# Routing per tile, earlier loads, expert weights refilled by halves, and identity transposes on TensorE in one encoder layer

## The chip, the cores and the metric

One NeuronCore of a Trainium2 chip runs the whole program. The engines are TensorE (PE; its weight loads are shown as PEld), VectorE (DVE), ScalarE (ACT), GpSimd (POOL) and SyncE (SP); SP, ACT and POOL also issue DMAs. The metric is the device time of one execution in microseconds, lower is better. Three runs of the kernel before took 1513.46, 1514.21 and 1515.96 us, median 1514.21 us.

## The reference

One layer, 1024 tokens of width 1024, all in float32:

```python
h = layer_norm(x, ln_in_g, ln_in_b)
mix = hybrid_mixer(h, ...)             # 8-head latent attention and 8-head windowed attention, then @ w_o
h = layer_norm(ALPHA * h + mix, ...)
xat = memory_cross_attention(h, mem, w_mq, w_mk, w_mv, w_mo)   # 256 memory tokens, 4 heads
h = layer_norm(ALPHA * h + xat, ...)
ffn = hierarchical_moe(h, ...)
h = layer_norm(ALPHA * h + ffn, ...)

def hierarchical_moe(h, w_group, b_group, w_expert, b_expert, w_gate_up, w_down):
    # best of 4 groups by h @ w_group + b_group; in it the best 2 of 8 experts by h @ w_expert + b_expert
    # gate = group probability * the expert's share among the two
    # every expert: (silu(x @ gate) * (x @ up)) @ w_down for the tokens that chose it (2048 rows in all)
    # out = for each token the sum of its two rows, each times its gate
```

Each of the 32 experts has 4.19 MB of gate-and-up weights and 2.10 MB of down weights.

## The kernel before

The 1024 tokens are 8 tiles of 128. Each engine runs its own list of instructions, written out by hand; semaphores join them.

**Start.** SP loads memory, `w_mk`, the first tile of x, `w_mv`, three more tiles and `w_in` (L387 to L396). ACT loads the identity and the first layer norm's gain and bias and then, in the same list, eleven loads of small tensors (L634 to L644), before its first copy, `memT` (L651). TensorE transposes the memory, projects it by `w_mk` (L1250) and `w_mv` (L1256), transposes the tiles of x (L1231) and starts on `w_in` (L1301).

**Output projection and memory attention.** A loop over steps `s` works on several tiles at once: output projection of tile `s`, memory queries of tile `s-1`, memory attention and its projection of tile `s-2`, and transposes and router product (L1490) of tile `s-4`. On DVE a step holds both residuals with their layer norms and, between them, the scaling of the memory attention's result (`om`, L1002) and the maxima of the next scores (L1008).

**Routing.** When the last tile's logits are copied out (L757), DVE chooses group and experts for all 8 tiles in one pass (from L1021), TensorE counts ranks (L1552, L1553), and 16 products of marks (L1564) build the table that says which token stands in which row of which item. An *item* is up to 128 rows of one expert: a first item for each of the 32 experts, and more items for experts with over 128 rows; here there are 33. POOL gathers an item's rows from DRAM (L570), TensorE transposes them (L1577).

**Experts.** Each item has a kind by its count of rows: a quarter (32 rows), a half (64), a half and a third quarter (96), or the whole (128). The matmul columns follow the kind: L1594 and L1659 are quarters, L1615 and L1676 halves, L1607 and L1670 wholes, for gate-up and down. TensorE's order per item is

```python
turn_act(s, i, kind)          # transposes of silu(gate)*up of item i
gate_up(1 - s, ..., i + 1)    # the next item's gate and up
turn_x(s, ...)                # transposes of the rows of item i + 2
down(s, ..., i)
```

There are three slots of weights. The first three experts are loaded ahead; for item `i` from 3 on SP waits until `gate_up(i-3)` is over, issues both halves of the gate-up load (L455), waits until `down(i-3)` is over, and issues the down load (L458); then it goes to item `i+1`. DVE multiplies the results by the gates as it copies them out (L1161 to L1178), POOL scatters them (L583).

**End.** When the last scatter has landed, SP loads each tile's pairs of rows (`pair`, L507). DVE adds the first row (L1203), POOL the second (L620), DVE makes the statistics (L1208 to L1211), POOL the root (L523), DVE the normalisation (L1216, L1217), POOL adds the bias (L625), and SP stores (L510).

## Time and profile before

| | us |
|---|---|
| median of three runs | 1514.21 |
| the profiled execution | 1516.36 |
| its span, first to last instruction | 1514.5 |
| PE busy | 1247.7 (82%) |
| DVE busy | 500.3 (33%) |
| ACT busy | 297.3 (20%) |
| POOL busy | 195.8 (13%) |
| HBM read and written | 271.34 MB, 29.88 MB |

### The profile page before, as it was taken

The page shows a single profiled execution, that of the slowest core. Times are in us where ns is not written, and L with a number is a line of the kernel's source. Part 1 is how long each engine was busy: PE and PEld are TensorE (multiplying, and loading weights), DVE is VectorE, ACT ScalarE, POOL GpSimd, SP SyncE. Part 2 cuts the span into 40 slices and gives each one's busy share as a digit, 9 for nine tenths or more (in the row PEclk, how much of TensorE's full clock was granted, in tenths as well). Part 3 has the DMA queues.
Part 4 walks back from the last instruction along what each step waited for, and adds up shares of the span by engine and source line. Part 5 has one row for each costly group of instructions (what it writes and reads, how often), then busy time and mean ns, then how long its engine had stood idle before and what let it go on. Part 6 is the DMA issues. An engine that isn't in the chain of part 4 may idle for free.

```text
span 1514.5 us, 21871 instructions
## 1 busy us (share of the span) xinstructions
PE 1247.7 (82%) x7520; PEld 706.3 (47%) x7521; DVE 500.3 (33%) x907; ACT 297.3 (20%) x739; POOL 195.8 (13%) x208
## 2 busy tenths in 40 slices
PE   2999999999998999999973899799785776997700
PEld 1645557776765566666852334244232332333300
DVE  3170025656663333333337021122111111111167
ACT  0112125554452011111220111111010110110100
POOL 1050100000000000000000211111111111110058
PEclk9999999999999999999985899899898898998855
DMA  9321012000033100000374399999999999998372
GB/s 343 120 98 56 0 30 49 1 2 1 1 87 121 72 14 29 28 29 28 115 270 159 146 353 408 356 392 392 346 403 408 381 390 374 376 386 331 110 295 97
DMA packets 88605, 287.71 MB, mean 190 GB/s; under 512 B 16256, under 2 KB 18688, under 8 KB 87424
## 3 DMA queue, kind: packets, MB, share of 16 engines
q1 hardware_dynamic: 74048, 265.76, 46.2%
q0 software_dynamic: 9504, 16.80, 3.0%
q8 instruction: 141, 2.31, 0.6%
q10 hardware_dynamic: 4896, 2.71, 0.6%
q14 instruction: 16, 0.13, 0.0%
HBM read 271.34 MB, written 29.88 MB: 199 GB/s over the span
## 4 chain that ended last, share of the span: by engine, by line
PE 79%; issue 8%; DVE 5%; POOL 2%; ACTq 2%; ACT 2%; DMA 1%; POOLq 0%; DVEq 0%; SPq 0%
PE psS L1615 13%; PE psS L1465 11%; PE psS L1301 7%; PE psS L1676 6%; PE psS L1594 5%; PE psS L1356 4%; PE psM L1527 4%; PE psT L1387 3%; PE psS L1659 2%; PE psT L1577 2%; PE psS L1607 2%; PE psT L1231 2%; PE psM L1413 2%; PE psS L1343 2%; PE psN L1434 1%
## 5 line engine op out<-in xcount | busy, mean ns | idle before, releaser
L1615 PE MATMUL psS<-w_gu,xgT 128*64 128x512 f32 x832 | 197.0, 625 | 28.5 <-issue 28.5
L1615 PEld LDWEIGHTS psS<-w_gu,xgT 128*64 128x64 f32 x832 | 62.5, 144 | 147.6 <-issue 147.6
L523 POOL TENSOR_TENSOR rstd<-var,neghalf 128x1 f32<-128x1 f32 x32 | 46.5, 1453 | 652.6 <-DVE var L850 652.6
L1465 PE MATMUL psS<-w_o,yT 128*128 128x512 f32 x256 | 115.1, 606 | 3.7 <-DMA w_o<-in_w_o 3.7
L1301 PE MATMUL psS<-hT,w_in_sb 128*128 128x512 f32 x256 | 113.2, 604 | 1.5 <-ACT hT L651 1.5
L1676 PE MATMUL psS<-w_dn,actT 128*64 128x512 f32 x416 | 95.3, 599 | 0.1
L1594 PE MATMUL psS<-w_gu,xgT 128*32 128x256 f32 x1152 | 78.8, 430 | 19.0 <-issue 18.9
L1301 PEld LDWEIGHTS psS<-hT,w_in_sb 128*128 128x128 f32 x256 | 49.4, 194 | 62.7 <-issue 60.7
L1465 PEld LDWEIGHTS psS<-w_o,yT 128*128 128x128 f32 x256 | 49.0, 195 | 61.3 <-issue 61.2
L1356 PE MATMUL psS<-kcat,qcat 128*128 128x512 f32 (+3 forms) x192 | 71.6, 499 | 0.0
L1161 DVE TENSOR_SCALAR ye<-psS,tab_y 32x256 f32<-32x256 f32 x72 | 34.5, 480 | 97.3 <-PE psS L1676 66.3
L986 DVE SCALAR_TENSOR_TENSOR hring<-hring,psS 128x512 f32<-128x512 f32 x32 | 22.0, 688 | 134.4 <-PE psS L1465 134.4
L1594 PEld LDWEIGHTS psS<-w_gu,xgT 128*32 128x32 f32 x1152 | 40.6, 123 | 50.5 <-issue 33.6
L1150 DVE TENSOR_TENSOR act<-gate_s,psS 64x512 f32<-64x512 f32 x26 | 18.0, 692 | 136.8 <-ACT gate_s L808 135.5
L1387 PE MATMUL psT<-ident,prob 128*128 128x128 f32 (+1 forms) x408 | 56.0, 277 | 7.7 <-DVE probT L944 6.4
L583 POOL DMA_INDIRECT expert_rows_scratch<-ye,tab_y x33 | 33.0, 1000 | 214.3 <-DVE ye L1178 150.3
L1527 PE MATMUL psM<-h1T,w_mq_sb 128*128 128x128 f32 x512 | 58.6, 276 | 0.8 <-ACT h1T L651 0.8
L1527 PEld LDWEIGHTS psM<-h1T,w_mq_sb 128*128 128x128 f32 x512 | 57.8, 192 | 1.0 <-issue 1.0
L1465 PE MATMUL psS<-w_mo_sb,omT 128*128 128x512 f32 x128 | 56.3, 593 | 0.7 <-ACT omT L651 0.7
L1387 PEld LDWEIGHTS psT<-ident,prob 128*128 128x128 f32 (+1 forms) x408 | 45.8, 138 | 21.7 <-issue 18.1
L1144 DVE TENSOR_TENSOR act_q<-gate_q,psS 64x256 f32<-64x256 f32 x13 | 5.5, 424 | 143.7 <-ACT gate_s L808 143.7
L1676 PEld LDWEIGHTS psS<-w_dn,actT 128*64 128x64 f32 x416 | 28.2, 137 | 51.9 <-issue 51.9
(299 smaller groups left out, 1717.8 us busy)
## 6 DMA issues: line engine op xcount, KB each, us to landing
w_gu<-in_w_gate_up SPq DMA_DIRECT2D x66, 2048.0 KB, 24.2
w_dn<-in_w_down SPq DMA_DIRECT2D x33, 2048.0 KB, 18.7
h_scratch<-hring SPq DMA_DIRECT2D x16, 512.0 KB, 3.1
pair<-expert_rows_scratch SPq DMA_DIRECT2D x8, 1024.0 KB, 11.7
hring<-h_scratch SPq DMA_DIRECT2D x12, 512.0 KB, 4.2
hring<-in_x SPq DMA_DIRECT2D x8, 512.0 KB, 8.9
w_in_sb<-in_w_in SPq DMA_DIRECT2D x1, 2560.0 KB, 25.3
w_mk_sb<-in_w_mk SPq DMA_DIRECT2D x1, 2048.0 KB, 15.7
```

The source lines that it names most:

```text
L523: nc.gpsimd.tensor_tensor(rstd[:, n:n + 1], var[:, n:n + 1], neghalf[:, 0:1], ALU.pow).then_inc(rstd_ready, 1)
L583: pool.indirect_dma_start(ye_d, bass.IndirectOffsetOnAxis(ap=tab_y[s][:, 0:1], axis=0), ye[s][:, :], None, bounds_check=last_row, oob_is_e ...
L1161: ins = V.tensor_scalar(ye[s][rows_, 2 * g * P:2 * (g + 1) * P], bank(5 - g // 2)[g * QUARTER_P:(g + 1) * QUARTER_P, 0:2 * P], gate[rows_] ...
L1231: ins = T(psT[0:rows_out, n % 2, i * P:(i + 1) * P], b, ident[:, :])
L1301: ins = mm(bank(2 + i % 4), w_in[:, k, c * P:(c + 1) * P], hT[:, k, cols], start=(k == 0), stop=(k == KC - 1))
L1356: ins = mm(ps[:, i * (D // nh) + c:i * (D // nh) + e], qcat[:, j % 2, h + i, :], kcat[:, h + i, c:e], start=True, stop=True)
L1387: ins = T(psT[0:keys, n % 2, i * P:(i + 1) * P], block_, ident[:, :])
L1465: ins = mm(bank(4 + c), stationary(k), weights(k, slice(c * 512, (c + 1) * 512)), start=(k == 0), stop=(k == steps - 1))
L1527: ins = mm(psM[:, h * P:(h + 1) * P], w_mq[:, k, h * P:(h + 1) * P], h1T[:, j % 2, k, :], start=(k == 0), stop=(k == KC - 1))
L1594: ins = mm(bank(3 - g // 2)[g * QUARTER_P:(g + 1) * QUARTER_P, 0:2 * P], xgT[s][:, k, first:first + QUARTER_P], w_gu[w][:, k, 2 * g * P:2 ...
L1615: ins = mm(bank(2 + c)[c * HALF_P:(c + 1) * HALF_P, :], xgT[s][:, k, 0:HALF_P], w_gu[w][:, k, c * 512:(c + 1) * 512], start=(k == 0), stop ...
L1676: ins = mm(bank(4 + c)[c * HALF_P:(c + 1) * HALF_P, :], actT[s][:, k * HALF_P:(k + 1) * HALF_P], w_dn[w][:, k, c * 512:(c + 1) * 512], sta ...
```

## The change

- **Start.** The second tile of x is loaded ahead of `w_mv`, and the eleven loads of small tensors go from ACT's list to SP's, behind `w_in`.
- **Routing.** DVE routes one tile per step of the loop (`route_step`): choice of the experts, running counts, and the marks of the tile before. TensorE adds to each router product three products for the ranks of the tile before and two for the table of the one before that. The table then holds the 32 first items only; items beyond them are found on DVE while the first three items run (`find_more_items`, `mark_more_items`, `finish_more_items`).
- **Loads.** The third expert's gate-up and the second's down weights are loaded before the last tile is stored. A slot's first gate-up half is refilled when TensorE is through with that half (`gu_half`), the second at the end of the product, and the gate-up load of item `i+1` is issued ahead of the down load of item `i`.
- **Branches.** The blocks of a kind stand in the order quarter, third quarter, half, whole; items past the end are nested conditions.
- **Gates.** They leave the table. The rows are scattered unscaled, and TensorE sums a tile's two rows as products with diagonal matrices of gates (L1836 of the kernel after); DVE adds the residual and makes statistics and centring, ACT scales, POOL adds the bias.
- **Identity transposes.** `keep_busy(n)` transposes the identity n times into a bank nobody reads: 40 while TensorE waits for the first gathered rows, 50 after the last item, 24 when the last rows are scattered.

ACT's list from the loads of the first layer norm on, before, and then the same place after:

```order
L632 DMA gb_106<-in_ln_in_g 128x1024
L633 DMA gb_106<-in_ln_in_b 128x1024
L634 DMA wuq_raw<-in_w_uq 128x2x768
L636 DMA wukv<-in_w_ukv 128x8x64 x2
L637 DMA gq<-in_g_q 128x2x1
L638 DMA gkv<-in_g_kv 128x1
L639 DMA pos_all<-in_positions 64x1024
L640 DMA pos_t<-in_positions 128x8x1
L641 DMA rope_f<-in_c_rope 128x4
L642 DMA inv_b<-in_c_inv 128x16
L644 DMA sink<-in_sinks 128x8 x2
L651 COPY memT<-psT 128x4x128 x4
```

```order
L690 DMA ident<-in_c_ident 128x128
L691 DMA gb_106<-in_ln_in_g 128x1024
L692 DMA gb_106<-in_ln_in_b 128x1024
L698 COPY memT<-psT 128x4x128 x4
L708 COPY kmT<-psS 128x512 x2
L708 COPY vm<-psS 128x512 x2
L698 COPY hT<-psT 128x4x128 x8
L719 COPY cq<-psS 128x512 x2
L719 COPY ckv<-psS 128x512
```

Between the layer norm's bias and the first copy nothing is left on ACT; those eleven loads stand on SP now, behind the four parts of `w_in`.

TensorE from the last tile but one to the first gathered rows (`xg`), before and after; `tri` and `ones` are the constants of the rank products, `mark` the marks of rows:

```order
L1231 MATMUL psT<-ident,hring 128x128 x8
L1490 MATMUL psN<-w_route_sb,h2T 128x36 x8
L1231 MATMUL psT<-ident,hring 128x128 x8
L1490 MATMUL psN<-w_route_sb,h2T 128x36 x8
L1552 MATMUL psS<-oh_sum,tri 128x256
L1553 MATMUL psS<-oh_sum,ones 128x256
L1558 MATMUL psS<-ident,item_cols 1x128 x2
L1564 MATMUL psS<-mark_item,mark_row 128x96 x16
L1570 TENSOR_LOAD n_items_t
L1570 ISA x2
L1577 MATMUL psT<-ident,xg_113 128x128 x8
```

```order
L1570 MATMUL psN<-oh,mark 128x32 x2
L1317 MATMUL psT<-ident,hring 128x128 x8
L1592 MATMUL psN<-w_route_sb,h2T 128x36 x8
L1562 MATMUL psN<-before,ones 128x32
L1564 MATMUL psN<-oh,tri 128x32 x2
L1570 MATMUL psN<-oh,mark 128x32 x2
L1562 MATMUL psN<-before,ones 128x32
L1564 MATMUL psN<-oh,tri 128x32 x2
L1570 MATMUL psM<-oh,mark 128x32 x4
L1661 MATMUL psS<-before,ones 128x32
L1666 MATMUL psM<-ident 128x128 x40
L1685 MATMUL psT<-ident,xg_113 128x128 x8
```

Behind each router product (L1490, now L1592) stand five small products, behind the last one eight, where sixteen products of marks stood; 40 transposes stand ahead of those of `xg`.

SP in its loop over the items, the first slot of the loop, before and after (`w_gu` and `w_dn` are gate-up and down weights of the slots, 107 and 110 those of the first, 108 that of the second):

```order
L491 ISA
L491 TENSOR_LOAD item_exp
L491 ISA x2
L492 REGISTER_ALU
L455 ISA
L455 DMA w_gu_107<-in_w_gate_up 128x4x1024
L455 ISA
L455 DMA w_gu_107<-in_w_gate_up 128x4x1024
L494 ISA
L458 ISA
L458 DMA w_dn_110<-in_w_down 128x4x1024
```

```order
L477 DMA w_gu_107<-in_w_gate_up 128x4x1024 x2
L521 UNCONDITIONAL_BRANCH
L521 ISA
L477 ISA
L477 DMA w_gu_108<-in_w_gate_up 128x4x1024
L477 ISA
L477 DMA w_gu_108<-in_w_gate_up 128x4x1024
L517 ISA
L480 ISA
L480 DMA w_dn_110<-in_w_down 128x4x1024
```

Before, the loop issues gate-up and then down of one slot; after, the down load of a slot stands behind the gate-up load of the next one.

```diff
-            sp.dma_start(hring[:, 0, :], a["x"][0:P, :]).then_inc(ld_x[0], 16)
+            for j in range(2):
+                sp.dma_start(hring[:, j, :], a["x"][j * P:(j + 1) * P, :]).then_inc(ld_x[j], 16)
             sp.dma_start(w_mv[:, :, :], ktile(a["w_mv"])).then_inc(ld_mv, 16)
...
+            sp.dma_start(wuq[:, :, :, :], a["w_uq"].rearrange("(k p) (h n) -> p k h n", p=P, n=QK)).then_inc(ld_wup, 16)
...
+                sp.dma_start(sink[:, r, :], bcast(a["sinks"])).then_inc(ld_small, 16)
...
+                if j == NT - 1:
+                    sp.wait_ge(o8_full, NT)
+                    load_gate_up(2, 2)
+                    sp.wait_ge(ae_full, 2 * PROJ_NO["E", NT - 1] + 2)
+                    load_down(1, 1)
...
+            def reload_gate_up(s, e, read):
+
+                sp.wait_ge(gu_half, read)
+                load_gate_up(s, e, (0,))
+                sp.wait_ge(gu_full, read)
+                load_gate_up(s, e, (1,))
+
+            def reload_down(s, e, read):
+                sp.wait_ge(y_full, read)
+                load_down(s, e)
+
+            reload_gate_up(0, 3, 1)
+            with sp.Fori(1, N_EXP // 3) as r:
+                for s in range(3):
+                    reload_gate_up((s + 1) % 3, r * 3 + (s + 1), r * 3 + (s - 1))
+                    reload_down(s, r * 3 + s, r * 6 + (2 * s - 4))
+            reload_gate_up(1, N_EXP - 1, N_EXP - 3)
+            reload_down(0, N_EXP - 2, 2 * (N_EXP - 4))
...
-            for t in range(NT + 2):
+            for t in range(NT + 1):
                 if t < NT:
-                    pool.wait_ge(first_added, t + 1)
-                    nc.gpsimd.tensor_tensor(h2_at(t), h2_at(t), pair[t][:, 1, :], ALU.add).then_inc(both_added, 1)
-                if 0 <= t - 1 < NT:
-                    rsqrt_of_variance(("out", t - 1))
-                if t - 2 >= 0:
-                    pool.wait_ge(scaled, t - 1)
-                    nc.gpsimd.tensor_tensor(h2_at(t - 2), h2_at(t - 2), gb3[:, 1, :], ALU.add).then_inc(out_ready, 1)
+                    rsqrt_of_variance(("out", t))
+                if t:
+                    pool.wait_ge(scaled, t)
+                    nc.gpsimd.tensor_tensor(h2_at(t - 1), h2_at(t - 1), gb3[:, 1, :], ALU.add).then_inc(out_ready, 1)
...
-            actq.dma_start(wuq[:, :, :, :], a["w_uq"].rearrange("(k p) (h n) -> p k h n", p=P, n=QK)).then_inc(ld_wup, 16)
...
-                actq.dma_start(sink[:, r, :], bcast(a["sinks"])).then_inc(ld_small, 16)
...
+            for t in range(NT):
+                n = LN_NO["out", t]
+                actq.wait_ge(centred, t + 1)
+                actq.wait_ge(rstd_ready, n + 1)
+                nc.scalar.activation(h2_at(t), h2_at(t), ACT.Copy, scale=rstd[:, n:n + 1]).then_inc(scaled, 1)
...
+            def route(j):
+
+                dve.wait_ge(r_ready, j + 1)
+                mine, lg = logits[:, j, :], logits[:, j, 0:N_GROUPS]
+                settle(V.tensor_tensor(mine, routed[:, j % 2, 0:ROUTE], route_b[:, :], ALU.add))
+                settle(V.tensor_reduce(gmax[:, j:j + 1], lg, X, ALU.max))
+                settle(V.scalar_tensor_tensor(gpen[:, :], lg, gmax[:, j:j + 1], ids(N_GROUPS), ALU.is_equal, ALU.mult))
+                settle(V.tensor_reduce(gid[:, :], gpen[:, :], X, ALU.min))
+                settle(V.tensor_scalar(gpen[:, :], ids(N_GROUPS), gid[:, 0:1], MASKED, ALU.not_equal, ALU.mult))
+                settle(V.tensor_tensor(elm[:, :].rearrange("p (g e) -> p g e", g=N_GROUPS),
+                                       mine[:, N_GROUPS:ROUTE].rearrange("p (g e) -> p g e", g=N_GROUPS),
+                                       gpen[:, :].unsqueeze(2).to_broadcast([P, N_GROUPS, PER_GROUP]), ALU.add))
...
+            def count_before(j):
+
+                if j:
+                    settle(V.tensor_tensor(tmp[:, 0, :], oh[:, j, 0, :], oh[:, j, 1, :], ALU.add))
+                    V.tensor_tensor(before[:, j, :], before[:, j - 1, :], tmp[:, 0, :], ALU.add).then_inc(before_ready, 1)
+                else:
+                    V.tensor_tensor(before[:, 0, :], oh[:, 0, 0, :], oh[:, 0, 1, :], ALU.add).then_inc(before_ready, 1)
+                dve.wait_ge(before_ready, j + 1)
+
...
+            def mark_rows(j, rank):
+
+                settle(V.tensor_tensor(tmp[:, :, :], oh[:, j, :, :], rank.unsqueeze(1).to_broadcast([P, TOP_K, N_EXP]), ALU.mult))
+                settle(V.tensor_reduce(posf[:, j, :], tmp[:, :, :], X, ALU.add))
+                for k in range(TOP_K):
+                    ins = V.tensor_scalar(mark[:, j % 2, k, :], iotas[:, N_EXP:], posf[:, j, k:k + 1], choice_up[:, j, k:k + 1],
+                                          ALU.is_equal, ALU.mult)
+                ins.then_inc(mark_ready, 1)
...
+                route(j)
+                count_before(j)
+                if j:
+                    mark_rows(j - 1, routed[:, j % 2, ROUTE:ROUTE + N_EXP])
+                if j >= 2:
+                    settle(V.tensor_tensor(table_acc[:, :], table_acc[:, :], routed[:, j % 2, ROUTE + N_EXP:ROUTE + 2 * N_EXP], ALU.add))
...
+                route_step(s - 4)
...
+            dve.wait_ge(rank_full, 1)
+            mark_rows(NT - 1, psN[:, ROUTE:ROUTE + N_EXP])
+            dve.wait_ge(table_full, 1)
+            settle(V.scalar_tensor_tensor(table[:, 0:N_EXP, 1], psM[:, 0:N_EXP], float(NO_ROW), table_acc[:, :], ALU.add, ALU.add))
+            V.tensor_scalar(table[:, 0:N_EXP, 0], table[:, 0:N_EXP, 1], 1, None, ALU.logical_shift_right).then_inc(table_ready, 1)
...
+            find_more_items()
+            activated(1, 1, kind_of(1))
+            results(0, 0, kind_of(0), 0)
+            mark_more_items()
+            activated(0, 2, kind_of(2))
+            results(1, 1, kind_of(1), 0)
+            finish_more_items()
+            find_gates()
...
+                dve.wait_ge(pair_summed, t + 1)
+                V.scalar_tensor_tensor(h, h, ALPHA, psS[:, t % 2, :], ALU.mult, ALU.add).then_inc(added, 1)
+                dve.wait_ge(added, t + 1)
+                V.bn_stats(stats[:, r, 0, :], h[:, 0:512])
+                settle(V.bn_stats(stats[:, r, 1, :], h[:, 512:D]))
+                settle(V.bn_aggr(mv[:, r, :], stats[:, r, :, :]))
+                V.tensor_scalar(var[:, n:n + 1], mv[:, r, 1:2], LN_EPS, None, ALU.add).then_inc(var_ready, 1)
+                V.scalar_tensor_tensor(h, h, mv[:, r, 0:1], g_psum, ALU.subtract, ALU.mult).then_inc(centred, 1)
...
+            def rank(j):
+
+                pe.wait_ge(oh_ready, j + 1)
+                if j:
+                    pe.wait_ge(before_ready, j)
+                    mm(psN[:, ROUTE:ROUTE + N_EXP], ones[:, :], before[:, j - 1, :], start=True, stop=False)
+                for k in range(TOP_K):
+                    ins = mm(psN[:, ROUTE:ROUTE + N_EXP], tri[:, :], oh[:, j, k, :], start=(k == 0 and j == 0), stop=(k == TOP_K - 1))
+                return ins
+
+            def fill_table(j, out, first, last):
+                pe.wait_ge(mark_ready, j + 1)
+                for k in range(TOP_K):
+                    ins = mm(out, mark[:, j % 2, k, :], oh[:, j, k, :], start=(first and k == 0), stop=(last and k == TOP_K - 1))
+                return ins
...
+                    if j:
+                        ins = rank(j - 1)
+                    if j >= 2:
+                        ins = fill_table(j - 2, psN[:, ROUTE + N_EXP:ROUTE + 2 * N_EXP], True, True)
...
+            rank(NT - 1).then_inc(rank_full, 1)
+            fill_table(NT - 2, psM[:, 0:N_EXP], True, False)
+            fill_table(NT - 1, psM[:, 0:N_EXP], False, True).then_inc(table_full, 1)
+            pe.wait_ge(before_ready, NT)
+            mm(bank(5)[:, 0:N_EXP], ones[:, :], before[:, NT - 1, :], start=True, stop=True).then_inc(count_full, 1)
...
+            def keep_busy(n):
+
+                for i in range(n):
+                    T(psM[:, i % 4 * P:(i % 4 + 1) * P], ident[:, :], ident[:, :])
+
+            pe.wait_ge(table_ready, 1)
+            keep_busy(40)
...
+                        if k == 3 and release:
+                            ins.then_inc(gu_half, 1)
...
+                        if k == 3:
+                            ins.then_inc(gu_half, 1)
...
+            def step(r, t):
+                i, s, w = r * 6 + (t + 2), t % 2, (t + 2) % 3
+                kind = kind_of(i)
+                turn_act(s, i, kind)
+                with pe.If(i + 1 < n_items):
+                    gate_up(1 - s, (w + 1) % 3, r * 3 + ((t + 3) // 2 + 1), r * 2 + ((t + 3) // 3 + 1), kind_of(i + 1))
+                    with pe.If(i + 2 < n_items):
+                        turn_x(s, r * 3 + ((t + 4) // 2 + 1))
+                down(s, w, i, r * 2 + ((t + 2) // 3 + 1), kind)
+                if t < 5:
+                    with pe.If(i + 1 < n_items):
+                        step(r, t + 1)
...
+            for t in range(NT):
+                if t == 0:
+                    keep_busy(50)
+                    pe.wait_ge(rows_done, 1)
+                    pe.wait_ge(gates_ready, 1)
+                    keep_busy(24)
+                pe.wait_ge(ld_pair[t], 16)
+                if t >= 2:
+                    pe.wait_ge(added, t - 1)
+                for c in range(2):
+                    for k in range(TOP_K):
+                        ins = mm(psS[:, t % 2, c * 512:(c + 1) * 512], gate_diag[:, TOP_K * t + k, :], pair[t][:, k, c * 512:(c + 1) * 512], start=(k == 0), stop=(k == TOP_K - 1))
+                ins.then_inc(pair_summed, 1)
...
```

## Rows read from the trace of the kernel before

**Rows 1.** The page's slices of 37.9 us: PE busy, granted clock, GB/s.

```profile
PE   2999999999998999999973899799785776997700
...
PEclk9999999999999999999985899899898898998855
...
GB/s 343 120 98 56 0 30 49 1 2 1 1 87 121 72 14 29 28 29 28 115 270 159 146 353 408 356 392 392 346 403 408 381 390 374 376 386 331 110 295 97
```

**Rows 2.** Timeline of the start: start us, us, engine line op, tiles, count, [idle before <-releaser].

```profile
28.96 1.61 ACTq L644 DMA_DIRECT2D sink<-in_sinks  x2
...
30.61 1.07 ACT L651 COPY memT<-psT 128x512 f32<-128x512 f32 x2 [28.63 <-issue]
...
33.99 16.11 PE L1250 MATMUL psS<-memT,w_mk_sb 128*128 128x256 f32 x64 [0.77 <-ACT memT L651]
...
63.67 1.04 PE L1231 MATMUL psT<-ident,hring 128*128 128x128 f32 x8
```

**Rows 3.** Windows: busy us (count) of PE, PEld, DVE, ACT, POOL; PEclk, DMA share, GB/s.

```profile
0.00:14.00 14.00, 1.94 (x8) 1.58 (x9) 0.02 (x1) 1.29 (x2) 0.33 (x6) 1.00 0.86 317
...
63.00:69.00 6.00, 4.90 (x34) 3.48 (x32) 0.10 (x1) 4.17 (x8) 0.00 (x0) 1.00 0.51 159
...
800.00:820.00 20.00, 5.76 (x17) 3.69 (x18) 17.25 (x85) 1.49 (x2) 1.87 (x2) 0.50 0.49 198
```

**Rows 4.** Timeline of the last steps of the loop and of the first routing.

```profile
765.40 1.95 PE L1490 MATMUL psN<-w_route_sb,h2T 128*128 128x36 f32 x16 [0.77 <-ACT h2T L651]
...
777.19 0.69 DVE L986 SCALAR_TENSOR_TENSOR hring<-hring,psS 128x512 f32<-128x512 f32 x1 [5.20 <-PE psS L1465]
...
788.72 3.60 PE L1490 MATMUL psN<-w_route_sb,h2T 128*128 128x36 f32 x16 [0.72 <-issue]
...
792.36 0.19 ACT L757 COPY logits<-psN 128x36 f32<-128x36 f32 x1 [3.73 <-PE psN L1490]
```

**Rows 5.** Timeline from the finished table to the first refill of weights.

```profile
828.09 0.20 DVE L1130 TENSOR_SCALAR table<-table 128x48 int32<-128x48 int32 x1
...
835.22 1.97 PE L1577 MATMUL psT<-ident,xg 128*128 128x128 f32 x8 [7.78 <-DMA xg<-h_scratch,tab_x]
...
837.87 16.88 PE L1607 MATMUL psS<-w_gu,xgT 128*128 128x512 f32 x32 [0.68 <-ACT xgT L792]
...
854.91 0.97 SPq L455 DMA_DIRECT2D w_gu<-in_w_gate_up  x2
```

**Rows 6.** Windows of the experts' stage.

```profile
838.00:1438.00 600.00, 500.11 (x3476) 209.73 (x3476) 101.50 (x170) 74.05 (x157) 75.82 (x125) 0.91 0.90 349
855.00:1394.00 539.00, 448.58 (x3170) 186.91 (x3168) 95.04 (x159) 69.52 (x148) 72.39 (x119) 0.92 0.98 379
880.00:960.00 80.00, 70.14 (x484) 28.76 (x480) 16.05 (x26) 11.43 (x24) 11.93 (x19) 0.98 1.03 406
```

**Rows 7.** Waits of SP: line <- releaser: us in total, times, longest us.

```profile
SPq L458 <- PE psS L1676: 232.4, 24, 15.9
```

**Rows 8.** The chain that ended last: start us, us, engine, tile, line.

```profile
1279.40 5.92 PE psS L1594 x64
...
1387.84 4.37 issue
...
1434.61 3.43 PE psS L1659 x32
```

**Rows 9.** Timeline of the end.

```profile
1453.84 1.22 DVE L1203 SCALAR_TENSOR_TENSOR h_first<-h_first,pair 128x1024 f32<-128x1024 f32 x1 [12.63 <-DMA pair<-expert_rows_scratch]
...
1480.28 0.68 DVE L1208 BATCH_NORM_STATS2 stats<-hring 128x6 f32<-128x512 f32 x1
...
1481.90 1.72 DVE L1216 TENSOR_SCALAR h_first<-h_first,mv,rstd 128x1024 f32<-128x1024 f32 x1
...
1503.64 5.15 POOL L625 TENSOR_TENSOR hring<-hring,gb 128x1024 f32<-128x1024 f32 x2 [0.93 <-DVE hring L1217]
```

**Rows 10.** The page's group of POOL's roots: busy us, mean ns, idle before.

```profile
L523 POOL TENSOR_TENSOR rstd<-var,neghalf 128x1 f32<-128x1 f32 x32 | 46.5, 1453 | 652.6 <-DVE var L850 652.6
```

547 lines of the change are left out of this document (268 added, 279 removed).

## The prediction

> **What bounds the kernel now.** I read the page's slices first: TensorE is busy nearly all of the time from the second slice to the twentieth, then there are three holes, the start, one round 800 us and the end, and from 830 to 1400 us the GB/s stay near 400 while the clock dips [rows 1]. So there are four stages to price. The timeline says what each hole is. At the start ACT's first copy comes at 30.61 after 28.63 idle, because its list issues DMAs until 28.96 + 1.61 = 30.57; TensorE's first product waits for that copy until 33.99 [rows 2]. Round 800, routing: the last logits are out at 792.36 + 0.19 = 792.55, the first product of the experts starts at 837.87, 45.3 us later [rows 4, 5]. In the experts' stage the windows count: 600 us from 838 to 1438 with 500 of TensorE, and the refills of weights from 855 to 1394 at 379 GB/s on average where an undisturbed stretch gives 406 [rows 6]. SP's own waits say why: 232 us in 24 waits of the down load for a down product [rows 7], with the next item's gate-up load, which TensorE needs first, queued behind it. The end is a chain DVE, POOL, DVE, POOL from 1453.84 to 1508.8 [rows 9].
>
> **1. Start.** What moves is eleven loads, from ahead of ACT's first copy to behind SP's `w_in`. The memory's transposes can then be copied at some 8 us, and what is late next is `w_mk`. Ahead of its end stand 1.05 MB of memory, its own 2.10 and 1.05 of the layer norm's gain and bias on ACT, 4.2 MB; 14 us at 317 GB/s moved 4.4 [rows 3], so 13.7 us against 33.99: 20 us less. `w_in` cannot take that back: all that stands up to it is 13.1 MB, the first slice alone moves 343 x 37.9 = 13.0 [rows 1], and TensorE wants it some 6 us after 63.67 - 20. On SP the eleven loads now stand ahead of the stores of the first tiles; those only make room for tiles that are used 50 us later. The rest up to 760 us is TensorE's own pace [rows 1] and moves along. Bounds: nothing, if `w_mk` itself came just at 33.99, and 24, if it is there before the copies. I take **-20**.
>
> The rows say that ACT stood 28.63 us [rows 2]. The Trainium skill (DMA: Bandwidth & Descriptors, Issuing engines are not separate DMA queues) says that DMAs of all issuing engines interleave on the same 16 DMA engines and that the issuing engine saves only its sequencer's time, usually small beside the transfer. By that the move is worth nearly nothing and the sum would be 20 more; by the row the sequencer's time is just what the first copy waits for, and I go by the row.
>
> **2. Work put into the loop, and routing.** The router product is 16 records in 1.95 us, 0.122 each, at full clock [rows 4]. The five small products are ten records, 1.2 us. Tiles 2 to 5 pay that on TensorE's path and tile 1 two products (0.5): +5.4; tile 6's falls into the wait for the last layer norm. At the last tile the clock is at half (3.60 us for the 16 [rows 4]): ten records, +2.3. DVE's step adds 21 instructions; in the dense stretch 85 take 20 us, 0.235 each [rows 3], so 4.9 us per tile. It stands between `om` and the next maxima or the residual, where DVE idles 5.20 us [rows 4], so I price it at nothing; without that cover up to 4.9 for each of the last two tiles.
>
> After the last logits: 15 instructions of choice, 3.5; three rank products at half clock, 1.4 and a hand-over of 0.2; four instructions of marks, 1.0; two table products, 1.1; two instructions, 0.7: 7.9 us, against 35.7 up to 828.29. From the table to the turned rows it was 835.22 - 828.29 = 6.9, and stays. The 40 identity transposes at 1.97/8 = 0.246 us [rows 5] are 9.8 at half clock, at full 1.04/8 [rows 2] 5.2: late by 0 to 2.9, I take 1.5. With 2.65 for transposes and copies the stretch is 19.0 instead of 45.3. Together **-18.6** (5.4 + 2.3 - 26.3); bounds -27 and -10.
>
> **3. Experts.** 379 GB/s for 539 us are 204 MB, at 406 503 us [rows 6]. Four terms replace the 600 us. First refill: 17.0 us after the first product starts, when the whole gate-up is over [rows 5]; a half is free at half of that, 8.4, or somewhat earlier if the clock is at full from the start: 8. The transfers: 503 at best, 539 as now. SP's list now asks in the order in which TensorE frees (gate-up of i+1, then down of i), so most of the 36 us between should go; but TensorE's work, 500 us [rows 6] and five loop returns of 4.37 [rows 8], is 522, hardly less, and each slot is freed only when TensorE is there: 518, that is 15 for hand-overs and for products at half clock. Last, the lag: 44 us pass from the last transfer to the last product [rows 6]. After item 25's gate-up weights seven gate-ups and nine downs are to come, 48 MB and 4 of rows, 129 us; TensorE takes from there 158.6 us now (1279.40 to 1438.0 [rows 8]), so at most 30 remain, and at least the last item's own 8. I take 18. 8 + 518 + 18 = 544, **-56**; bounds -81 (8 + 503 + 8) and -9 (8 + 539 + 44). DVE's search for more items (some 26 and 12 instructions, 6 and 6 us) lies beside gate-up products of 7 us and more; it costs something only if those wait for it. The result copies lose a gate and keep their form.
>
> **4. End.** From the last product to the first pair 15.8 us, as now. The 50 transposes take 6.5 to 12.3, and the way out of the loop 4.4 or twice that, against some 10 until the rows are scattered; the 24 lie under the first pair's load: late by 0 to 8, I take 3. Four products are eight records of at most 0.53 (16.88/32 [rows 5], the first of them at half clock), 4.2; at full clock throughout I take 0.43, 3.4. Per tile DVE has the sum (1.22 [rows 9], the source in PSUM), statistics and variance (1481.90 - 1480.28 = 1.62), centring 1.22 and two waits of 0.1: 4.26; POOL has a root of 1.45 [rows 10] and an addition of 5.15/2 [rows 9], 4.0: eight tiles take 34. Then ACT and POOL 4.0 and the store and end 5.7 (1514.5 - 1508.8): 15.8 + 3 + 3.4 + 34 + 4 + 5.7 = 65.9 against 76.5, **-10.6**; bounds -18 and +8.
>
> **Sum.** -20 - 18.6 - 56 - 10.6 = -105.2, from the profiled execution's 1516.36 (span 1514.5 and 1.9 around it) to 1411.2. Its time is 2.15 above the median 1514.21, so 1409 us.
>
> **The rivals.**
> - *The experts' stage keeps its pace.* TensorE's 522 us are so near to the transfers that its slots, not SP's order, may set when a refill starts; then only the first refill gains, 47 us less: 1456. For it: TensorE is at 8 and 9 tenths in most of these slices [rows 1]. Against it: SP's 232 us [rows 7]. 0.15.
> - *Identity transposes do not bring the clock up.* Between 63 and 69 us nearly only transposes ran, after dense products, and the clock stayed at 1.00 (2.4 GHz) [rows 3]: they hold it, but no row shows them raising it from 0.50 (1.2 GHz), where it lies round 810 us [rows 3]. If not, the first gate-up starts at half clock (+3), both waits overrun (+3), and at the end each tile's products take twice 3.4, 6.9 us, and set the pace: 8 x 6.9 instead of 3.4 + 34, +18. 1433. The Trainium skill (TensorE: Matmul & The Clock Gate, Part 4: PE-mode transpose) says that the full clock does not engage for transposes; of holding it the trace says otherwise. 0.09.
> - *Both floors are reached*: 519 in the experts' stage, 1384. For it: 880 to 960 ran at 406 with TensorE at 70 of 80 us [rows 6]. 0.10.
> - *Slower.* The new nesting makes TensorE's instruction stream jump more often, and a jump under loaded DMA queues costs it 4.37 us [rows 8]. If each of 31 steps pays one that no product hides, that is 135 us, 1544; it decides from 105/31 = 3.4 us a step. Against it: such gaps stand at loop returns, while from 880 to 960, some five items, TensorE idled for 10 us in all [rows 6]. 0.03.
>
> **How the numbers follow.** The forecast, 0.62, has its own range of 1388 to 1432 (start 0 to 24, routing 10 to 27, end as bounded). With the floors and most of the first rival: 1380 to 1450. Less than 0.2% (3 us) is what a measurement of this kernel cannot tell from no change; only a mixture of the first and the last rival falls there, 0.01. Faster 0.96, slower 0.03.
>
> **What would show it.** ACT's first copy by 10 us and the first product by 14; the last logits some 12 us earlier; the first expert product 19 us after them; the first refill 8 us after that; GB/s over 400 without dips; the last transfer within 20 us of the last product; eight tiles at 4.3 us each in the end. It is wrong if the experts' stage stays above 570 us, if the clock is at half in the last 60, or if the first product still waits for a load past 25 us.

## The result and the profile after

The changed kernel takes 1505.34 us (median of 20 runs, 1498.72 to 1511.66), the kernel before in the same runs 1515.28 us (20 runs): a ratio of 0.9931, interval 0.992 to 0.9943. That is 0.7% faster, clear of noise, where 7% had been forecast. The profiled execution took 1510.19 us, 4.9 over that median, and its span is 1508.3; stages below are of single profiled executions and can differ from the medians by so much.

The slices of the page of the kernel after (37.7 us each: PE busy, granted clock, GB/s), to be held against [rows 1]:

```profile
PE   7999989999999999999978889789786578698865
...
PEclk9999999999999999999969899899997788799978
...
GB/s 355 195 14 56 1 79 1 1 2 1 2 98 182 1 14 29 28 29 28 262 281 209 312 361 386 345 339 353 386 332 405 341 358 348 365 325 239 162 249 154
```

The hole at the start and the one round 800 us have nearly gone. From 830 to 1400 us the GB/s are not over 400 without dips, as the forecast wanted, but lower than before, and the clock there falls to 7 and 8 tenths. The timeline of the kernel after gives the stages (start us, us, engine, line, tiles, and in brackets the idle time before and its releaser), beside [rows 2, 4, 5 and 9]:

```profile
7.23 0.59 ACT L698 COPY memT<-psT 128x512 f32<-128x512 f32 x1 [5.25 <-PE psT L1317]
...
14.45 15.69 PE L1336 MATMUL psS<-memT,w_mk_sb 128*128 128x256 f32 x64 [4.61 <-DMA w_mk_sb<-in_w_mk]
...
781.49 0.24 ACT L805 COPY routed<-psN 128x100 f32<-128x100 f32 x1 [5.86 <-PE psN L1570]
...
798.40 13.97 PE L1713 MATMUL psS<-w_gu,xgT 128*128 128x512 f32 x32 [1.43 <-ACT xgT L838]
...
805.54 20.05 SPq L477 DMA_DIRECT2D w_gu<-in_w_gate_up  x4
...
1440.54 3.64 PE L1769 MATMUL psS<-w_dn,actT 128*32 128x256 f32 x32 [4.98 <-issue]
...
1459.20 23.95 PE L1836 MATMUL psS<-pair,gate_diag 128*128 128x512 f32 x48 [3.31 <-DMA pair<-expert_rows_scratch]
...
1465.90 1.22 DVE L1297 SCALAR_TENSOR_TENSOR h_first<-h_first,psS 128x1024 f32<-128x1024 f32 x1 [18.91 <-PE psS L1836]
```

The second row of the table contains the first.

| stage | before | after | difference | forecast |
|---|---|---|---|---|
| up to the first product with `w_mk` | 33.99 | 14.45 | -19.5 | -20 |
| up to the first experts' product | 837.87 | 798.40 | -39.5 | -38.6 |
| from there to the last down product | 600.1 | 645.8 | **+45.7** | **-56** |
| from there to the end | 76.5 | 64.1 | -12.4 | -10.6 |

(837.87 to 1438.0 and 798.40 to 1440.54 + 3.64 = 1444.2; 1508.3 - 1444.2 = 64.1.) Three stages came out within 2 us of the forecast. The experts' stage lost what they gained: 102 us between +45.7 and -56. Its windows in the kernel after, to be held against [rows 6]:

```profile
798.40:1444.20 645.80, 516.54 (x3512) 214.17 (x3512) 108.39 (x234) 74.39 (x157) 76.52 (x124) 0.89 0.85 325
...
805.50:1411.00 605.50, 488.58 (x3331) 201.75 (x3330) 102.64 (x224) 71.14 (x151) 73.14 (x119) 0.89 0.88 339
```

Columns as in [rows 3]. TensorE is busy 16.4 us longer than in [rows 6] and idle 129 instead of 100 us; the DMA engines have a share of 0.85 instead of 0.90. What TensorE waits for in that stretch of the kernel before (engine line <- releaser: us, times, longest):

```profile
PE psS L1615 <- issue: 28.5, 13, 3.9
PE psM L1629 <- issue: 19.9, 3, 7.0
PE psS L1594 <- issue: 18.9, 10, 4.2
```

And in the kernel after:

```profile
PE psS L1713 <- issue: 46.2, 14, 6.4
PE psM L1739 <- issue: 25.4, 7, 5.6
PE psS L1702 <- issue: 19.6, 20, 4.9
```

No row of either kernel's full list names a DMA. Nor does the chain of waits in the same stretch (the run of work and waits that ended last), here its shares by line in the kernel before, as far as the line goes:

```profile
by line: PE psS L1615 32.7%; issue 16.2%; PE psS L1676 15.6%; PE psS L1594 13.0%; PE psS L1659 6.2%; PE psS L1607 5.4%; PE psT L1577 5.3%; PE psS L1670 2.3%; PE psM L1643 1.6%; PE psM L1629 0.8%; PE psM L1638 0.2%; DVE ye L1178 0.1%; DVE ac
```

The same of the kernel after:

```profile
by line: PE psS L1713 36.8%; issue 20.0%; PE psS L1789 14.9%; PE psS L1702 11.7%; PE psS L1769 5.8%; PE psT L1685 5.1%; PE psS L1783 2.1%; PE psM L1756 1.6%; PE psM L1739 0.9%; PE psN L1677 0.6%; PE psM L1751 0.2%; DVE act L1238 0.1%; ACT g
```

The landings of the transfers settle that it isn't weights under another name. In the kernel before, from item 3 on (the first item is 0), each half of the gate-up weights had landed before TensorE came to the product that reads it, 28.0 us ahead at item 3 and still 0.9 us at item 29, where it was closest; in the kernel after it was always 26 us or more, and the down weights were 20 us ahead or more in both. So TensorE does not wait for weights in either kernel; SP waits for TensorE (its 232 us of [rows 7] as well), and what stands between TensorE's products is "issue". A gap shows what that is. TensorE's timeline at 893 us, between the transposes of one item and the gate-up of the next:

```profile
892.62 0.41 PE L1756 MATMUL psM<-ident,act 64*128 64x64 f32 x4
897.57 9.17 PE L1713 MATMUL psS<-w_gu,xgT 128*64 128x512 f32 x32 [4.54 <-issue]
```

The branch at that place, line 1722, which asks whether there is a third quarter (count: least, median, most ns, then when):

```profile
L1722 PEldq COMPARE_BRANCH  x1: 3733/3733/3733, 893.3 to 893.3; - x1
```

The code loads during that branch (queue: packets, MB, share):

```profile
q8 instruction: 1, 0.02, 1.4%
```

The gap is 4.54 us; the branch that skips the block of the third quarter takes 3.73 of them; meanwhile one packet of 16 KB comes on q8, the instruction queue whose packets fall in number when TensorE's code gets shorter (runs 4, 8 and 11). This is read as TensorE standing for its own code; the runs below test it.

### The profile page after: what moved, and what is told of

The parts are those of the page before. It is cut to its first block, busy times and chain, and to the rows that moved or that the text cites. A ratio compares the mean times of both kernels' runs of the same rounds, so it can differ in the third digit from the quotient of the medians.

```text
span 1508.3 us, 22028 instructions
## 1 busy us (share of the span) xinstructions
PE 1309.5 (87%) x7774; PEld 740.3 (49%) x7775; DVE 496.6 (33%) x1006; ACT 307.2 (20%) x747; POOL 169.0 (11%) x200
## 3 DMA queue, kind: packets, MB, share of 16 engines
q0 software_dynamic: 9504, 16.80, 3.0%
## 4 chain that ended last, share of the span: by engine, by line
PE 79%; issue 11%; DVE 5%; DMA 2%; ACT 1%; POOL 0%; POOLq 0%; DVEq 0%; SPq 0%
PE psS L1713 16%; PE psS L1551 11%; PE psS L1387 7%; PE psS L1789 6%; PE psS L1702 5%; PE psS L1442 4%; PE psM L1633 4%; PE psT L1473 3%; PE psS L1769 3%; PE psT L1685 2%; PE psM L1499 2%; PE psT L1317 2%; PE psS L1429 2%; PE psN L1520 1%; PE psS L1447 1%
## 5 line engine op out<-in xcount | busy, mean ns | idle before, releaser
L1713 PE MATMUL psS<-w_gu,xgT 128*64 128x512 f32 (+1 forms) x896 | 238.9, 658 | 47.6 <-issue 46.2
L1713 PEld LDWEIGHTS psS<-w_gu,xgT 128*64 128x64 f32 (+1 forms) x896 | 76.9, 155 | 192.8 <-issue 191.2
L578 POOL TENSOR_TENSOR rstd<-var,neghalf 128x1 f32<-128x1 f32 x32 | 40.7, 1273 | 674.6 <-DVE var L913 643.7
L1789 PE MATMUL psS<-w_dn,actT 128*64 128x512 f32 x416 | 98.4, 616 | 8.5 <-issue 8.5
L1250 DVE COPY ye<-psS 32x256 f32<-32x256 f32 x72 | 30.3, 420 | 102.4 <-PE psS L1789 76.6
L1473 PE MATMUL psT<-ident,prob 128*128 128x128 f32 (+1 forms) x408 | 55.4, 275 | 7.7 <-DVE probT L1007 6.4
L636 POOL DMA_INDIRECT expert_rows_scratch<-ye,tab_y x33 | 33.5, 1017 | 208.5 <-DVE ye L1265 161.9
```

Source lines behind the costliest of these rows:

```text
L578: nc.gpsimd.tensor_tensor(rstd[:, n:n + 1], var[:, n:n + 1], neghalf[:, 0:1], ALU.pow).then_inc(rstd_ready, 1)
L636: pool.indirect_dma_start(ye_d, bass.IndirectOffsetOnAxis(ap=tab_y[s][:, 0:1], axis=0), ye[s][:, :], None, bounds_check=last_row, oob_is_e ...
L1250: ins = V.tensor_copy(ye[s][rows_, 2 * g * P:2 * (g + 1) * P], bank(5 - g // 2)[g * QUARTER_P:(g + 1) * QUARTER_P, 0:2 * P])
L1473: ins = T(psT[0:keys, n % 2, i * P:(i + 1) * P], block_, ident[:, :])
L1713: ins = mm(bank(2 + c)[rows_of(c), :], xgT[s][:, k, tokens], w_gu[w][:, k, c * 512:(c + 1) * 512], start=(k == 0), stop=(k == KC - 1))
L1789: ins = mm(bank(4 + c)[c * HALF_P:(c + 1) * HALF_P, :], actT[s][:, k * HALF_P:(k + 1) * HALF_P], w_dn[w][:, k, c * 512:(c + 1) * 512], sta ...
```

## Experiments

Each of the twelve kernels ran beside the kernel before, and the ratio is to its time in the same runs (medians 1514.91 to 1517.88). "Stage" is from the first experts' product to the end of the last down product in the profiled execution; "in branches" is the part of TensorE's idle time during which one of its branch records was in progress (summed from the records of the trace), "fetches" the 16 KB packets on its instruction queue in the stage, "clock" the granted clock of the stage.

| kernel | median us | ratio to before, interval | stage | PE idle | in branches | fetches | clock |
|---|---|---|---|---|---|---|---|
| before | 1515.28 | 1 | 600.1 | 99.9 | 62.6 | 98 | 0.91 |
| after | 1505.34 | 0.9931 (0.992 to 0.9943) | 645.8 | 129.2 | 81.5 | 98 | 0.89 |
| 1. after, old order of blocks | 1478.29 | 0.9757 (0.9727 to 0.9788) | 613.1 | 108.4 | 58.4 | 98 | 0.91 |
| 2. before, new order of blocks | 1556.50 | 1.028 (1.0254 to 1.0307) | 636.5 | 122.8 | 79.9 | 99 | 0.89 |
| 3. after, no identity transposes | 1514.66 | 0.9992 (0.9972 to 1.0013) | 654.3 | 133.0 | 79.0 | 96 | 0.89 |
| 4. after, no 32-row kind | 1439.06 | 0.9494 (0.9469 to 0.9519) | 582.9 | 65.9 | 27.5 | 72 | 0.94 |
| 5. 4 with the old refills | 1458.82 | 0.9622 (0.9595 to 0.965) | 596.5 | 74.0 | 28.6 | 71 | 0.93 |
| 6. after, old refills | 1499.08 | 0.9883 (0.9854 to 0.9911) | 640.9 | 123.7 | 76.1 | 99 | 0.89 |
| 7. before, no 32-row kind | 1508.01 | 0.9944 (0.9927 to 0.9961) | 595.0 | 74.2 | 23.6 | 67 | 0.94 |
| 8. 4, steps written out | 1428.99 | 0.9424 (0.9402 to 0.9446) | 568.1 | 54.4 | 1.1 | 59 | 0.96 |
| 9. after, quarter refills | 1456.78 | 0.9593 (0.9552 to 0.9634) | 591.3 | 87.9 | 45.1 | 99 | 0.93 |
| 10. before, quarter refills | 1461.29 | 0.9633 (0.9605 to 0.966) | 548.7 | 61.2 | 30.6 | 98 | 0.94 |
| 11. after, steps written out | 1444.61 | 0.9526 (0.95 to 0.9552) | 584.6 | 81.1 | 55.4 | 86 | 0.92 |
| 12. before, steps written out | 1502.03 | 0.9922 (0.9895 to 0.9949) | 586.3 | 88.9 | 33.5 | 86 | 0.93 |

The idle time outside of branches, 37 us before and 48 after, is in part short register, load and semaphore instructions between products (13 and 16 us of records); what the rest is, no run separates.

**1 and 2: the order of the blocks, undone in one kernel and put into the other.** The bodies of the blocks are left out here. In gate-up, transposes and down of the kernel after:

```diff
-with pe.If((kind & LOW_QUARTER) > 0):      # first
 with pe.If((kind & THIRD_QUARTER) > 0):
+with pe.If((kind & WHOLE) > 0):
 with pe.If((kind & LOW_HALF) > 0):
-with pe.If((kind & WHOLE) > 0):
+with pe.If((kind & LOW_QUARTER) > 0):      # last
```

> The kernel after, with TensorE's four blocks of a kind in the old order (third quarter, whole, half, quarter) in gate-up, transposes and down; all else as in the kernel after. Theory A, the order of the blocks: a branch that skips the quarter and the third quarter in a row goes past some 256 records, a whole 16 KB piece of TensorE's code, which then has to be fetched while TensorE stands (3.7 to 5.6 us at single branches of the trace after); apart, the blocks that run hide the fetch. It expects the experts' stage at 600 to 620 instead of 646 us and 1460 to 1480 us in all. Theory B, the loads (new order of refills, release by halves, early loads) make TensorE wait: no change, 1505 +- 4. Theory C, the nested conditions and the two items ahead of the loop cost whatever the order: 1505 +- 8.

> The kernel before, with the blocks of a kind in the new order (quarter, third quarter, half, whole); all else as before. Theory A (order of the blocks): 20 to 45 us slower, 1535 to 1560. Theories B (loads) and C (nesting): 1515 +- 5.

Both moved as theory A says. The new order costs the kernel before 41.5 us (1556.50 - 1514.98) and its return gives the kernel after 27. The window of the experts' stage of kernel 1:

```profile
799.05:1412.10 613.05, 504.61 (x3513) 214.60 (x3513) 108.36 (x234) 74.21 (x157) 76.43 (x125) 0.91 0.89 342
```

And of kernel 2:

```profile
840.62:1477.10 636.48, 513.62 (x3476) 213.19 (x3476) 101.50 (x170) 74.15 (x157) 74.77 (x123) 0.89 0.86 329
```

Stage, idle time and clock change together: with the old order in the kernel after -33 us of stage, with the new one in the kernel before +36. Of these, 23 and 17 are idle time in branches; 12 and 13 are products that ran longer at the lower clock (504.6 against 516.5 and 513.6 against 500.1 us busy for the same products). The number of fetches stays the same: what changes is how long TensorE stands for them. The loads and the nesting are the same within each pair, so neither explains it.

**3: the identity transposes.** The three calls of `keep_busy` are left out.

> The kernel after without any of the identity transposes (40, 50 and 24). If they raise the clock ahead of the first experts' product and of the last rows: the first gate-up takes 17 instead of 14 us and the products of the last tiles are paced by half clock, 1508 to 1520. If they do nothing, since the products raise the clock themselves: 1505 +- 3. If they themselves run late in the waits: 1500 to 1503.

9.3 us slower, but the reason given accounts for only a third of it. Windows of kernel 3, without the transposes; the clock is the third number from the end:

```profile
790.00:796.00 6.00, 2.52 (x10) 2.25 (x10) 2.45 (x15) 1.61 (x3) 1.65 (x3) 0.50 0.00 1
801.70:810.00 8.30, 8.30 (x13) 3.63 (x14) 0.00 (x0) 0.00 (x0) 1.18 (x2) 0.66 0.13 36
```

Its first product in the timeline:

```profile
801.66 16.80 PE L1712 MATMUL psS<-w_gu,xgT 128*128 128x512 f32 x32 [0.68 <-ACT xgT L838]
```

Windows of the kernel after, where the 40 stand from 789.87 to 795.75:

```profile
792.00:796.00 4.00, 3.87 (x33) 3.63 (x32) 0.00 (x0) 0.00 (x0) 3.16 (x6) 0.93 0.51 148
798.40:812.00 13.60, 13.60 (x32) 6.11 (x33) 0.00 (x0) 0.00 (x0) 1.03 (x1) 1.00 0.45 160
```

Without the transposes the first product starts at 0.50 (1.2 GHz; 0.66 over its first 8.3 us) and takes 16.80 us, with the 40 it runs at 1.00 (2.4 GHz) in 13.97: 2.8 us. It also starts 3.3 us earlier with them, but 2.9 of these were there before any transpose: the last logits' copy stood at 784.40 us in kernel 3 and at 781.49 in the kernel after, whose code is the same up to there. So the 40 are worth some 3.2 us. The other 74 gave nothing: the end takes 64.1 us in both (1520.1 - 1456.0 and 1508.3 - 1444.2). TensorE idles there again until the rows come, and the first products of pairs run at half clock with the transposes, too, as two more windows of the kernel after show:

```profile
1452.00:1456.00 4.00, 2.84 (x24) 2.61 (x24) 0.00 (x0) 0.00 (x0) 0.00 (x0) 1.00 0.47 145
...
1459.20:1465.00 5.80, 5.80 (x7) 2.52 (x8) 0.00 (x0) 0.00 (x0) 0.00 (x0) 0.50 1.01 425
```

Of the 11.8 us between the two profiled spans, 5.7 lie in the rest of the experts' stage and have no cause that this pair shows. The range of 1508 to 1520 us was met, but in part for a reason that fell, the pace of the last tiles.

**4: less code.** The kind of 32 rows goes; its items are worked on as halves, and TensorE's code loses three blocks.

```diff
-V.tensor_scalar(kinds[:, 0, :], cnt[:, :], float(QUARTER_P), float(LOW_QUARTER), ALU.is_gt, ALU.add)
+V.tensor_scalar(kinds[:, 0, :], cnt[:, :], -1.0, float(LOW_QUARTER), ALU.is_gt, ALU.add)
...
-with pe.If((kind & LOW_QUARTER) > 0):      # in gate_up, turn_act and down
-    ...
```

> The kernel after, with the kind of 32 rows left out: items of up to 32 rows are worked on as halves (the result is the same), and TensorE's quarter blocks go from its code, some 196 of 700 records a step. Five items then cost 7.1 + 3.65 instead of 3.66 + 1.93 us, +26 of work. Theory A: 26 halves no longer skip quarter and third in a row, and the five short items no longer stand 45 us for code; 98 fetches of 16 KB become some 70; experts' stage 590 to 615, 1450 to 1475 in all. Theory B (loads): the 26 us hidden or added, 1505 to 1530. Theory C (nesting): 1500 to 1515.

66 us faster than the kernel after, 76 faster than before, although five items cost more work. Theory A had set 30 to 55. Fetches fall from 98 to 72, idle time in branches by 54 us. And now TensorE's waits name the weights for the first time, though the waits in the code are the same, against registers (kernel 4, columns as above):

```profile
PE psS L1702 <- DMA w_gu<-in_w_gate_up: 6.6, 2, 5.2
PE psS L1713 <- DMA w_gu<-in_w_gate_up: 5.9, 3, 4.2
...
PE psS L1780 <- DMA w_dn<-in_w_down: 3.0, 3, 2.4
```

**5 and 6: SP's order of refills, undone with and without the 32-row kind.**

```diff
-reload_gate_up((s + 1) % 3, r * 3 + (s + 1), r * 3 + (s - 1))
+reload_gate_up(s, r * 3 + s, r * 3 + (s - 2))
 reload_down(s, r * 3 + s, r * 6 + (2 * s - 4))
...
-    sp.wait_ge(gu_half, read)
-    load_gate_up(s, e, (0,))
     sp.wait_ge(gu_full, read)
-    load_gate_up(s, e, (1,))
+    load_gate_up(s, e)
```

> The kernel after without the kind of 32 rows (1439.1 us measured), and with SP's old order of refills: a slot's gate-up load in one, when the whole product is through, then the down load of the same item, then the next item. Here the DMA engines are busy for 0.99 to 1.01 of the time from 900 to 1300 us, so the weights are close to the bound. Theory A (refills matter once TensorE no longer stands for code): first refill 8 us later and gate-up loads queued behind waits for down products, 1455 to 1475. Rival, the new order is worth nothing in any case: 1439 +- 4.

> The kernel after, its blocks and kinds as they are, with SP's old order of refills and no release by halves. Theory A: TensorE with its stops for code is the bound of the experts' stage (SP waits for TensorE for 570 us of it, loads land 12 us after their issue), and the order of the refills matters little: 1505 to 1515. The forecast's reading, that SP's order held back the transfers (47 us of the 56 forecast): 1545 to 1555.

Where TensorE's code still stops it (6), the old refills cost nothing; they are 6 us faster. In the profiled executions 3.3 us of the difference lie ahead of the first experts' product (795.14 against 798.40) and were there at the last logits (777.89 against 781.49), ahead of any refill; 4.9 lie in the stage, and why is open. Where it stops less (5), the same edit costs 20 us: 1458.82 against 1439.06. What a part of the change is worth depends on what bounds the stage.

**7: the kernel before with less code**, by the same edit as 4.

> The kernel before without the kind of 32 rows (as halves; the result is the same), all else as before. Theory A (TensorE's code bounds the stage before, too): 26 us of work more, about 50 of its 100 idle us less, so 1485 to 1505. The forecast's reading (SP's order and the transfers bound the stage, TensorE's idle time is waiting for weights): 1515 to 1530.

Neither range was met: 8 us faster. Idle time in branches falls by 39 us as theory A wants, but the time does not, since other waits of TensorE take its place in kernel 7:

```profile
PE psS L1615 <- DMA w_gu<-in_w_gate_up: 17.7, 10, 3.1
PE psS L1594 <- DMA w_gu<-in_w_gate_up: 15.2, 5, 5.0
```

33 us of waits for gate-up weights, which no row of the kernel before showed. So the old refills were the next bound, close behind the code, as the 0.9 us by which weights were in time at item 29 say too.

**8, 11 and 12: TensorE's steps written out.** Instead of a loop of six steps there is one after the other for every item up to 31 (in 12 from item 0 on); the branches on the kind stay.

```diff
-with pe.Fori(0, MAX_ITEMS // 6) as r:
-    with pe.If(r * 6 + 2 < n_items):
-        step(r, 0)
+for i in range(2, N_EXP):
+    step(i)
```

> The kernel after without the kind of 32 rows, and TensorE's steps for items 2 to 31 written out one after the other instead of a loop of six steps; the branches on the kind stay. The five returns of the loop stop TensorE for 4 to 5 us each, 23 us in the trace. Theory A: these go, but the transfers are near their limit then: 1418 to 1432. Rival, the transfers alone are the bound already, and the same time shows as waits for weights: 1439 +- 4. Rival, longer code is fetched more often and costs more: over 1443.

> The kernel after with all kinds and its order of blocks, and TensorE's steps for items 2 to 31 written out instead of a loop of six. In the trace after, the five returns cost 23 us, and the first skip behind each of them another 3 to 5, 20 us in all. Theory A: the stops at the returns and behind them go, those at the skips of quarter and third quarter elsewhere stay: 1462 to 1485. Rival, the stop moves to other branches, since each piece of code is fetched once in any case: 1495 to 1510.

> The kernel before, with TensorE's steps for all items written out instead of a loop of six; all else as before. With the kernel after written out in the same way (1444.6 us measured) it shows what the other parts of the change are worth when TensorE's loop no longer stops. The stage of the experts is 600 us before and 585 us in the kernel after written out; 52 us lie outside it (first experts' product 39.5 us earlier, end 12.4 us shorter). If the returns and what follows them cost before as they do after: stage 545 to 565, 1460 to 1480, 15 to 35 us above the kernel after written out. If the old order of refills then sets the pace: stage 580 to 595, 1495 to 1510, 50 to 65 us above it.

8 is the fastest kernel of the study, 87 us under the kernel before, and in it TensorE no longer stands in branches (1.1 us). Its chain of waits in the experts' stage, by line, leads through SP's queue and the transfers:

```profile
by line: SPq L477 28.0%; PE psS L1713 23.8%; SPq L480 14.7%; PE psS L1780 9.8%; PE psS L1702 5.7%; DMA w_gu<-in_w_gate_up 4.8%; PE psS L1763 3.0%; PE psT L1685 2.7%; PE psS L1774 2.4%; issue 2.1%; PE psN L1677 0.9%; PE psM L1750 0.7%; PE ps
```

The window in which it refills, with the DMA engines busy for 0.99 of the time:

```profile
809.00:1332.00 523.00, 471.64 (x3084) 194.01 (x3087) 101.67 (x215) 71.16 (x148) 71.68 (x117) 0.96 0.99 380
```

11 gained 61 us, more than theory A gave: the five returns went and fetches fell to 86, and the clock rose. How much of the 61 is due to each of these was not separated. Here the stops at skips of quarter and third quarter stay (55.4 us in branches). 12 gained 13, because the weights take over at once; its chain, by line, is led by them:

```profile
by line: DMA w_gu<-in_w_gate_up 24.3%; PE psS L1615 18.8%; SPq L455 12.3%; PE psS L1676 9.2%; PE psS L1594 7.7%; SPq L458 6.3%; PE psS L1607 5.1%; issue 4.3%; PE psS L1659 3.8%; PE psT L1577 2.9%; PE psS L1670 2.3%; SPq L491 0.8%; PE psM L1
```

Between 12 and 11 lie 57 us; of the 56.3 between their profiled spans 54.5 are outside the experts' stage (1499.4 - 586.3 against 1443.1 - 584.6): so much the start, the routing and the end of this change are worth where the loop doesn't eat them.

**9 and 10: the transfers taken away.** Each refill brings one of four parts along k, as

```diff
-sp.dma_start(w_gu[s][:, 4 * h:4 * h + 4, :], gu[:, 4 * h:4 * h + 4, :])
+sp.dma_start(w_gu[s][:, 4 * h:4 * h + 1, :], gu[:, 4 * h:4 * h + 1, :])
```

> The kernel after, but each refill of weights brings one of its four parts along k (a quarter of the bytes, the rest of a slot keeps the expert before; the experts' sums are therefore others). All waits, issues, blocks and kinds stay. It measures TensorE's pace with the transfers out of the way. Theory A1, TensorE stops for its own code and a fetch takes its time whatever else is moved: experts' stage 625 to 645 as now, 1487 to 1505. Theory A2, the fetch is slow because it stands beside weight transfers: stops of 2 us instead of 4 to 6, stage 570 to 600, 1430 to 1465. Rival, TensorE waits for weights after all: stage 540 to 560, 1400 to 1420.

> The kernel before, with refills of a quarter of the bytes in the same way (the experts' sums are others). Forecast's reading (transfers in SP's old order bound the stage, TensorE needs 522 us): stage 522 to 540, 1436 to 1455. Theory A1 (the code bounded it already): stage 580 to 600, 1495 to 1515. Theory A2 (fetches slow beside transfers): stage 545 to 575, 1460 to 1490.

Theory A2 held by its times in 9 and, at the low edge of its range, in 10: with the same code and the same 98 or 99 fetches the stage loses 54.5 and 51.5 us. The 548.7 us of 10 are only 9 above the range of the forecast's reading; what rules that reading out is that no weights were late in the kernel before, as the landings above show. The window of the stage in kernel 10:

```profile
835.40:1384.05 548.65, 487.49 (x3476) 203.16 (x3476) 101.49 (x170) 74.05 (x157) 75.96 (x125) 0.94 0.38 124
```

The return of TensorE's loop is a branch of its own (count: least, median, most ns). In the kernel before:

```profile
L1687 PEldq COMPARE_BRANCH  x8: 86/5879/7427, 951.3 to 1478.2; - x8
```

In kernel 10, the same code beside a quarter of the transfers:

```profile
L1689 PEldq COMPARE_BRANCH  x8: 86/4596/5092, 945.5 to 1427.1; - x8
```

Median 5.88 us beside full refills, 4.60 beside a quarter; in the kernel after 5.97, in kernel 9 3.95, not the 2 that A2 had named. The 16 KB packet itself takes 1.0 us in all four (median), so the time is lost round it, not in it. The kernel before without the transfers needs 548.7 us for the stage, not the 522 that the forecast gave TensorE alone, and with them 600: its bound was TensorE's stream. Of the 51 us between, 32 are idle time in branches and 13 products that ran longer at the lower clock.

## Why the prediction failed, step by step

**Start: held.** -19.5 against -20. `w_mk` ended the wait, as forecast (14.45 against 13.7), and ACT's first copy came at 7.23. The row on ACT's queue decided rightly: the issuing engine's 28 us were what the first copy waited for. The Trainium skill (DMA: Bandwidth & Descriptors, Issuing engines are not separate DMA queues) holds that such time is usually small; it was not here, where the first product came 19.5 us earlier.

**Routing and the work in the loop: held.** The last logits were out at 781.49 + 0.24 = 781.7, 10.8 us earlier (12 forecast), and the first product followed after 16.7 us (19.0 forecast). The rival that transposes do not raise the clock fell: between 789.87 and 795.75 only transposes ran, and the clock went from 0.50 to 1.00 (0.50 from 790 to 792, 0.93 from 792 to 796), while in run 3, with the same products ahead and no transposes, it stayed at 0.50. The Trainium skill (TensorE: Matmul & The Clock Gate, Part 4: PE-mode transpose) holds that the full clock does not engage for transposes; these windows differ. The 50 and 24, priced at 3 us of delay for a full clock in the end, neither delayed nor gave anything: run 3 has the same 64.1 us.

**Experts: the step that failed.** The stage went over 570 us, the forecast's own sign of being wrong. The first refill came 7.1 us after the first product (8 forecast). The second term, "most of the 36 us between should go; TensorE's work, 500 us, and five loop returns of 4.37 is 522", is the wrong one, in two ways.

First, its 500 + 22 left 78 of TensorE's 100 idle us [rows 6] out, as waits for weights that a better order of refills would remove. They were not: no wait of TensorE in that stage had a DMA as releaser, the chain had no transfer in it, and all weights had landed in time. SP's 232 us [rows 7] were read the wrong way round: SP waiting for TensorE shows that TensorE is late, not that SP's list is. Where weights do hold TensorE (runs 4, 5, 7, 8 and 12), the profile says "DMA w_gu". The caveat that "issue" may hide a wait for weights in such loops made this reading look safer than it was. Run 10 gives the size: 600 us were 549 of TensorE's own stream and 51 that it lost beside the transfers, mostly in stops for code and to the clock; run 6 gives the order of refills its worth here, none.

Second, the order of the blocks was in the diff and had no term. Putting the quarter beside the third quarter makes a half skip some 256 records of code at once, and a fetch brings about as many (196 records less a step saved 26 of 98 fetches in 31 steps, some 234 each). Before, the half stood between the two quarters, and theory A has its 7 us of products cover a fetch. Runs 1 and 2 measure the order as 33 and 36 us of stage, with the clock that falls after the stops; which fetch hides behind which product was not traced one by one.

The remainder: 613.1 - 600.1 = 13 us of the kernel after with the old order. There the products for further items stand on TensorE, priced at nothing because only DVE's part was looked at:

```profile
848.45 0.60 PE L1674 MATMUL psN<-ident,item_cols 128*1 128x128 f32 x4
848.98 3.75 PE L1677 MATMUL psN<-more_item,more_row 128*128 128x16 f32 x32
855.74 0.45 PE L1739 MATMUL psM<-ident,act_q 64*128 64x64 f32 x2 [3.02 <-issue]
```

That is 4.35 us of products and 3.02 behind them, where TensorE reads the number of items (L1806); the next half's gate-up then took 9.70 instead of 7.09 us. Of these 10 us the first product gave back 2.9 (13.97 against 16.88 us), so some 6 of the 13 are not accounted for.

The last term, the lag of 18 us, was some 33 (the last refill was issued at 1398.35 and landed about 13 us later, the last product ended at 1444.2), of which two stops ahead of the last two items' products are 10.6 (5.58 and 4.98 us, with 16 KB packets on q8 in both).

**End: the pace held, the sum by luck.** -12.4 against -10.6: DVE's tiles follow at 1469.98 - 1465.90 = 4.08 us, 4.26 forecast. But the first pair came 15.0 us after the last product, not 15.8 + 3, and the first tile's products, at half clock, took 6.7 us until DVE began, not the 3.4 priced at full clock: two misses of over 3 us that cancel.

**The rivals.** That the experts' stage keeps its pace named the right mechanism and got 0.15; its price was the old pace. The slower one, jumps of TensorE's stream, was right on the place and wrong on the cause: not more long branches (36 over 0.5 us in the stage after, 43 before), but skips in a row behind which TensorE stands. Its 3.4 us a step came out as 45.7/31 = 1.5. Together the two were given 0.18, and the range ended at 1450.
